# Encoder layer on eight cores: finished heads transposed by DMA, x chunks loaded from ScalarE's queue, six PSUM banks in rotation

**Trace summary.** The page is one execution under the profiler, slowest core; times in us unless marked ns, Lnnn a source line. Parts: engine busy times, 40 slices in busy tenths (PEclk is TensorE's granted clock), DMA queues, the critical chain, the costliest instruction groups (busy, mean ns, idle before and its releaser), DMA issues.

```text
span 1446.2 us, 29175 instructions; the slowest of 8 cores (1439.9 to 1446.2 us)
## 1 busy us (share of the span) xinstructions
PE 1386.8 (96%) x10883; PEld 950.7 (66%) x10883; DVE 1007.6 (70%) x1655; ACT 531.0 (37%) x977; POOL 99.9 (7%) x149
## 2 busy tenths in 40 slices
PE   4799999999999999999999999999999999999996
PEld 2344444577669667877777777777777777777745
DVE  2258377644655558688988877777787777777777
ACT  3357451489882322232232222222222222222244
POOL 1212120000000000000000000000000000000000
PEclk9999999999999999999999999999999999999999
DMA  8986314202308601444444443344444334453436
GB/s 212 184 188 204 76 34 97 53 8 62 87 4 209 112 1 30 74 83 86 74 81 88 88 85 72 75 79 88 89 88 87 73 72 77 88 102 67 76 76 222
DMA packets 45485, 132.00 MB, mean 91 GB/s; under 512 B 4641, under 2 KB 13858, under 8 KB 45218
## 3 DMA queue, kind: packets, MB, share of 16 engines
q0 software_dynamic: 25200, 90.45, 34.9%
q1 hardware_dynamic: 19858, 38.63, 8.5%
q10 hardware_dynamic: 288, 1.05, 0.2%
HBM read 212.16 MB, written 8.39 MB: 153 GB/s over the span
## 4 chain that ended last, share of the span: by engine, by line
PE 82%; DVE 7%; DMA 6%; issue 3%; ACT 2%; POOL 0%; DVEq 0%; SPq 0%; ACTq 0%; POOLq 0%
PE psum L1025 33%; PE psum L1041 17%; PE psum L641 8%; PE psum L971 5%; PE psum L728 4%; PE psum L708 3%; PE psum L1017 3%; DMA arena<-xT_own 3%; PE psum L1092 3%; PE psum L897 2%; DMA arena<-rope 1%; DMA arena<-win 1%; PE psum L766 1%; DVE arena L1696 1%; PE psum L600 1%
## 5 line engine op out<-in xcount | busy, mean ns | idle before, releaser
L1025 PE MATMUL psum<-arena 128*128 128x258 bf16 x4480 | 526.6, 273 | 6.2 <-DVE arena L1825 5.5
L1025 PEld LDWEIGHTS psum<-arena 128*128 128x128 bf16 x4480 | 435.6, 97 | 105.6 <-issue 10.4
L1041 PE MATMUL psum<-arena 128*128 128x512 bf16 x1152 | 274.5, 379 | 0.0
L1346 ACT ACTIVATE arena<-arena 128x512 f32<-128x512 f32 x120 | 98.0, 817 | 424.6 <-DVE arena L1833 205.4
L641 PE MATMUL psum<-arena 128*128 128x512 bf16 (+1 forms) x864 | 192.5, 379 | 0.5 <-DMA arena<-win 0.5
L1041 PEld LDWEIGHTS psum<-arena 128*128 128x128 bf16 x1152 | 112.2, 97 | 103.0
L641 PEld LDWEIGHTS psum<-arena 128*128 128x128 bf16 (+1 forms) x864 | 81.8, 97 | 94.0 <-issue 0.9
L1278 ACT ACTIVATE arena<-psum 128x1024 bf16<-128x1024 f32 x128 | 129.4, 1024 | 20.8 <-PE psum L708 14.8
L1782 DVE TENSOR_TENSOR arena<-psum,arena 128x512 f32<-128x512 f32 x160 | 109.7, 686 | 18.9 <-PE psum L1041 18.9
L1765 DVE SCALAR_TENSOR_TENSOR arena<-arena 128x512 f32<-128x512 f32 x120 | 89.5, 746 | 36.8 <-ACT arena L1346 36.8
L1351 ACT ACTIVATE arena<-arena 128x512 f32<-128x512 f32 x88 | 54.9, 624 | 121.1 <-DVE arena L1768 121.1
(11 more groups left out here) (167 smaller groups left out, 1440.8 us busy)
## 6 DMA issues: line engine op xcount, KB each, us to landing
arena<-wup POOLq DMA_DIRECT2D x44, 1024.0 KB, 8.6
arena<-wdn POOLq DMA_DIRECT2D x32, 512.0 KB, 9.8
arena<-xT_nat SPq DMA_DIRECT2D x16, 513.0 KB, 9.7
arena<-win POOLq DMA_DIRECT2D x4, 2048.0 KB, 21.8
arena<-xT_oth SPq DMA_DIRECT2D x16, 512.0 KB, 5.0
arena<-wout POOLq DMA_DIRECT2D x4, 2048.0 KB, 21.6
arena<-xT_own SPq DMA_DIRECT2D x14, 513.0 KB, 9.6
arena<-rope SPq DMA_DIRECT2D x34, 128.0 KB, 4.3
```

Source lines behind the costliest of these rows:

```text
L1025: m = e.matmul(group(g)[:, h, :], weights[:, k, :], tokens[:, k, 256 * h:256 * h + 258], start=first and k == 0, stop=last and k == 7, ski ...
L1041: m = e.matmul(ps(6 + n % 2), w[:, j, c0:c0 + 128], actT[:, act_slot(cbase + j), t0:t0 + 512], start=j == 0, stop=j == nch - 1)
L1346: e.activation(quad_dst(quad), quad_src(c, quad)[:, :, 1:257], AF.Identity, bias=cb[:, ch:ch + 1], scale=cw[:, 3 * ch + 1:3 * ch + 2]).the ...
```

**Timings so far.**

- time, median of 3: 1448.29 us (1447.51 to 1450.64)
- the profiled execution: 1447.69 us, span of its slowest core 1446.2 us
- busy over the span: PE 1386.8 us (96%), DVE 1007.6 us (70%), ACT 531.0 us (37%), POOL 99.9 us (7%)
- 100 to 150 us, busy of 50: PE 49.09, DVE 38.50, ACT 35.98, DMA share 0.77
- 150 to 200 us, busy of 50: PE 49.55, DVE 25.50, ACT 22.82, DMA share 0.24
- 200 to 250 us, busy of 50: PE 50.00, DVE 36.35, ACT 13.99, DMA share 0.38
- chain that ended last: PE 82%, DVE 7%, DMA 6%, issue 3%, ACT 2%

**Reference program.**

```python
u = rmsnorm(h, norm1_g[l])
proj = jnp.einsum('bsd,de->bse', u, w_in[l])     # [q | k | v | f], 2560 columns
q = axial_rope(rmsnorm(q, q_norm_g[l]), cos_r, sin_r, cos_c, sin_c)
k = axial_rope(rmsnorm(k, k_norm_g[l]), cos_r, sin_r, cos_c, sin_c)
a_out = rmsnorm(attention_group(q, k, v), attn_out_g[l])
f_out = rmsnorm(fourier_group(f, w_fmix[l]), fourier_out_g[l])
h = h + jnp.einsum('bse,ed->bsd', jnp.concatenate([a_out, f_out], -1), w_out[l])
# then a gated, convolved MLP and a last rmsnorm
```

**Modification.** Heads of full tiles are transposed from qr into qT or kT by a DMA transpose on SyncE's queue, right behind the rope load of the tile four later; only the two halo tiles (2 rows each) still go through TensorE, into a small tensor qTh. The x chunks of the other half are asked for by ScalarE in its own order of work. The ring takes six PSUM banks, and the buffers qr, VectorE's first fold and the first scores wait for the transposes' semaphores.

```diff
 def ring_bank(n):
-    return 2 + (4 + n) % 5
+    return 1 + (5 + n) % 6
...
-TAILS_AFTER = {("post", 4): (0, 1), ("f", 0): (14,), ("f", 1): (15,), ("f", 2): (16,), ("fold", 0): (31, 32),
-               ("fold", 1): (33,)}
-for _p in list(range(5, 17)) + list(range(20, 34)):
-    TAILS_AFTER[("post", _p)] = (_p - 3,)
+HALO = (16, 33)
+TAILS_AFTER = {("f", 2): (16,), ("fold", 1): (33,)}
+
+def turned_value(j):
+    return 16 * len([i for i in range(j % 4, j + 1, 4) if i not in HALO])
...
-        qT = at(R_Q, 16416, BF16, "p (h t) -> p h t", t=1026)
+        qT = at(R_Q, 16384, BF16, "p (h t) -> p h t", t=1024)
+        qTh = at(R_Q + 16384, 32, BF16, "p (h t) -> p h t", t=2)
...
 TensorE, ring_tile(n)
-                elif n < 5:
-                    e.wait_ge(s_qn, n)
+                elif n == 1:
+                    e.wait_ge(s_fevD, 3)
+                elif n < 6:
+                    e.wait_ge(s_qn, n - 1)
                 else:
-                    before, j = RING[n - 5]
+                    before, j = RING[n - 6]
...
 TensorE, scores(p)
                 if p == 0:
-                    e.wait_ge(s_tail, 34)
+                    e.wait_ge(s_fo, 12)
+                    e.wait_ge(s_tail, 2)
+                    for i in range(4):
+                        e.wait_ge(d_tr[i], turned_value(32 - (32 - i) % 4))
                 elif p == 1:
-                    e.wait_ge(s_fo, 15)
+                    e.wait_ge(s_fo, 14)
...
 ScalarE
+            def other(k):
+                e.wait_ge(s_sq, 13 + k)
+                e.wait_ge(s_xcv, 13 + k)
+                e.dma_start(out=stg[k % 4][:, 0:1024], in_=xr_d[:, k * 1024:(k + 1) * 1024]).then_inc(d_stg[k % 4], 16)
...
+                if what == ("post", 7):
+                    for k in range(4):
+                        other(k)
                 for k in OTH_AFTER.get(what, ()):
                     if k < 16:
                         square_oth(k)
+                    if 4 <= k + 3 < 16:
+                        other(k + 3)
...
 VectorE, post(p) and fold(i)
-                if p >= 4:
-                    e.wait_ge(s_trn, p - 3)
+                if p - 4 in HALO:
+                    e.wait_ge(s_trn, HALO.index(p - 4) + 1)
+                elif p >= 4:
+                    e.wait_ge(d_tr[p % 4], turned_value(p - 4))
...
                 if i == 0:
-                    e.wait_ge(s_trn, 34)
+                    e.wait_ge(s_trn, 2)
+                    for j in range(4):
+                        e.wait_ge(d_tr[j], turned_value(32 - (32 - j) % 4))
...
 SyncE
+            def turn(j):
+                if j in HALO:
+                    return
+                kind, t, hb = POSTS[j]
+                dst = kT[:, :, t * 128:(t + 1) * 128] if kind == "k" else \
+                    qT[:, 4 * hb:4 * hb + 4, t * 128:(t + 1) * 128]
+                e.wait_ge(s_qr, j + 1)
+                e.dma_start_transpose(out=dst, in_=qr[j % 4][:, 0:256 if kind == "k" else 512]).then_inc(d_tr[j % 4], 16)
+
             for p in range(1, 4):
                 rope(p + 3)
+                turn(p - 1)
             for what in RING:
                 kind, p = what
-                if kind == "post" and p + 3 < len(POSTS):
-                    rope(p + 3)
+                if kind == "post":
+                    if p + 3 < len(POSTS):
+                        rope(p + 3)
+                    turn(p - 1)
                 if what == ("post", 7):
-                    for k in range(4):
-                        other(k)
                     for to, src in ((cw, cw_d), (cb, cb_d), (hm, hm_d), (g2T, g2_d), (gFT, gF_d)):
                         e.dma_start(out=to, in_=src).then_inc(d_small, 16)
-                for k in OTH_AFTER.get(what, ()):
-                    if k + 4 < 16:
-                        other(k + 4)
```

More of the change, by code:

```diff
@@ L541, in build_program @@
         d_y = [sem(f"d_y{i}") for i in range(4)]
+        d_tr = [sem(f"d_tr{i}") for i in range(4)]
         s_xst, s_tile, s_trn, s_ab = (sem(n_) for n_ in ("s_xst", "s_tile", "s_trn", "s_ab"))
@@ L644, in tail @@
             def tail(j):
-                _, rows, heads = post_src(j)
-                if j == 0:
+                if j == HALO[0]:
                     e.wait_ge(d_id, 16)
                     e.wait_ge(s_fev, 5)
-                elif j == 1:
-                    e.wait_ge(s_fevD, 3)
                 else:
-                    e.wait_ge(s_tail, j - 1)
+                    e.wait_ge(s_tail, 1)
                 e.wait_ge(s_qr, j + 1)
[L655 to L658, removed]
+                for h in range(4):
+                    m = e.transpose(ps_bf(0)[:, h * 128:h * 128 + 2], qr[j % 4][0:2, h * 128:(h + 1) * 128],
+                                    ident[0:2, 0:2])
                 m.then_inc(s_trn, 1)
@@ L795, in halo_scores @@
                     m = e.matmul(ps(b)[:, c:c + 8].rearrange("p (h t) -> p h t", t=2),
-                                 kT[:, kv, sc * 128:(sc + 1) * 128], qT[:, 4 * kv:4 * kv + 4, 1024:1026], start=True,
+                                 kT[:, kv, sc * 128:(sc + 1) * 128], qTh[:, 4 * kv:4 * kv + 4, :], start=True,
                                  stop=True)
@@ L1211, in tail @@
             def tail(j):
[L1212 to L1217, removed]
+                hb = HALO.index(j)
+                e.wait_ge(s_trn, hb + 1)
+                e.activation(qTh[:, 4 * hb:4 * hb + 4, :],
+                             ps_bf(0)[:, 0:512].rearrange("p (h t) -> p h t", t=128)[:, :, 0:2],
                              AF.Copy).then_inc(s_tail, 1)
@@ L1998, in rope @@
                 e.dma_start(out=ropet[r % 4], in_=rope_d[row:row + 128, :]).then_inc(d_rope[r % 4], 16)
[L2000 to L2003, removed]
             for r in range(4):
```

**Effect.** New time over old: 1.0104, so slower.

The kernel is slower: 1463.75 us at the median of four executions (1463.5 to 1464.55) against 1448.64 us for the kernel before, a ratio of 1.0104 with a 95% interval from 1.0086 to 1.0121. That is 15 us. The chip has a second, slower state, and all times and ratios here are of executions outside it.

What follows compares the result with a forecast made beforehand. TensorE was taken to bound the kernel from about 76 to 276 us. Gains of 2.7 us after 158 us and 1.5 us before sum to 4.2 us, so 1448.3 - 4.2 = 1444 us, range 1438 to 1455.

Steps and rivals of the forecast that it cites:

- TensorE gains 5.4 us from 96 transposes: Projection tiles, about 76 to 276 us: 96 full transposes leave TensorE, 16 x 0.22 + 16 x 0.12 = 5.4 us.
- the later half: The changed stretch after 158 us: nothing comparable stands in the way, so 2.7 us of gain are kept.
- the earlier half: The changed stretch before 158 us: most of its half of the gain expected lost, 1.5 us allowed.
- the weight block: Tile 17's weights, asked for by GpSimd only at 140.31 us; TensorE already waits 0.45 us at 158.12.
- 1.5 us: Gain allowed before 158 us despite the wait for tile 17's weights, since x chunks load sooner.
- The x chunks leave SyncE's queue and load sooner: Before 158 us: the reason given for allowing 1.5 us of gain there.
- ScalarE now waits in its own program for VectorE: Before ScalarE asks for x chunks: a wait listed among what the change adds, with no size given.
- The way to the other side: Slow transposes delay rope rows; 32 tiles lose about half a microsecond each: about 1456 us; slower by over 0.2% 0.29.

**Why the prediction was wrong.**

It forecast 1444 us, 4 us faster; 1463.75 us were measured, 15 us slower. The main cause is the move of the x requests (the loads of the other half's x, 16 chunks of 512 KB) from SyncE to ScalarE: with them back on SyncE, and transposes by DMA and six banks kept, the kernel takes 1447.66 us, a ratio of 1.000 to the kernel before (0.997 to 1.003). With this move alone, transposes still on TensorE, it is 8 us slower. The gain that was forecast did not come either: with the move undone the kernel is no faster than before, whose median in the same round was 1445.78 us.

- TensorE gains 5.4 us from 96 transposes: right for the later half, where nothing else waits. From the last sum of squares of x to the first of the 16 fold tiles that end the ring (that part begins behind 158 us in the kernel before) TensorE took 65.5 us before (161.56 to 227.08) and takes 62.8 us now (181.54 to 244.37). That is the 2.7 us forecast for the later half.
- Most of the earlier half is lost at the weight block, and 1.5 us are kept: the loss was right, its place and size were not. With x back on SyncE, TensorE waited 4.7 to 8.8 us over the eight cores for ScalarE's squares of the other half's x, in the kernel before at most 2.0 us. Its wait for the weight block was 1.4 to 3.9 us against 0.5 to 3.4 us. A TensorE that is ahead meets the next input that is not there, and this input was asked for 3.5 us later (97.7 against 94.2 us at the median of the cores), behind transposes that SyncE holds until VectorE has written the heads. The clock also fell after the stop (granted 0.50 from 100 to 105 us on the slowest core, a tile of 5.9 us in place of 3.6 us). So even without the harmful part nothing was gained.
- "The x chunks leave SyncE's queue and load sooner", for which part of the 1.5 us was allowed: this is the step that failed. The first four were asked for sooner, at 87.6 us in place of 94.2 us at the median of the cores, yet the first square began later, at 102.6 us in place of 99.9 us. The requests met the last of a weight block and the rope rows and DMA transposes of SyncE's queue, and all of these came late: rope rows (the rotation tables) landed after 15.9 us on the slowest core, 6.4 us before. VectorE, which needs them, fell behind, and with it the whole stage. With only these four on ScalarE, and DMA transposes, the kernel was 0.81% slower. It takes both parts: with the transposes on TensorE and the same early requests, rope rows landed after 5.8 us on the slowest core and the first square began at 96.4 us; with DMA transposes and the requests on SyncE, rope rows landed after 6.9 us. The Trainium skill ("DMA: Bandwidth & Descriptors", section "Issuing engines are not separate DMA queues") says that transfers of all issuing engines run on the same 16 DMA engines and interleave; the trace agrees in so far as x on a queue of its own slowed the rope rows of SyncE's queue, but only beside the transposes.
- "ScalarE now waits in its own program for VectorE": named, and given no price. It is the second half of the cause. A chunk's request waits until VectorE has read the buffer; on SyncE that wait held up only other requests, on ScalarE it holds up the norms and squares that VectorE and TensorE need next. With only the later twelve requests on ScalarE the kernel was 0.54% slower and TensorE waited 13.6 us for squares on the slowest core, against 7.5 us with all requests on SyncE. In the changed kernel the longest such wait was 11.15 us, since VectorE was late already, and TensorE stood still for 11.21 us behind it.
- The way to the other side, by which "a transpose takes several times as long as a plain load of its size" and the rope rows queue behind it, to about 1456 us: right that rope rows come late, wrong about why. Between 186 and 245 us, where little else loads, transposes of 64 and 128 KB land after 2.5 us at the median and rope rows of 128 KB after 2.2 us; and the transposes without the moved requests left the time at 1447.66 us.

What stays open: why rope rows, transposes and x slow one another so much when x has a queue of its own. On the slowest core of the changed kernel the DMA engines were busy all the time from 100 to 110 us (share 1.08) and moved 125 GB/s, where they had moved 283 GB/s at a share of 0.89; how much of that is the transposes' packets, and how much the rope rows' place behind transposes in SyncE's queue, was not tried. Nor was what the six banks do alone. That the early requests alone, without DMA transposes, cost nothing is read from rope rows and first squares, not from a time of its own.

**What to carry to other kernels.**

A DMA request that has to wait belongs on an engine with nothing else to do: put into the program of a computing engine, its wait for a third engine stops work that others need. Even there it stands behind the waits ahead of it: with transposes ahead of them on SyncE the x requests came 3.5 us later. A request made earlier is not yet a gain: the same early request brought the first square 3.5 us sooner without DMA transposes and 2.7 us later beside them, so look at the landing times of all transfers in the window. And before counting what a busy engine saves, look up which input it would reach next and when that input arrives.

**What the runs showed of the hardware.**

A DMA transpose from SBUF to SBUF of 64 or 128 KB landed about as fast as a plain load of 128 KB when little else was in flight (2.5 against 2.2 us at the median, 186 to 245 us of the changed kernel), but its issue held SyncE for 1.17 us at the median, against 0.33 us for a rope row. The Trainium skill ("Advanced Engine Details and Errata", section "X-Bar Transpose (TRN2)") says that transposes are as fast as regular DMAs, and these landing times agree to 0.3 us.

Between 70 and 112 us of the changed kernel the same transfers took 17.1 us (transposes) and 15.9 us (rope rows) at the median on its slowest core. With only the first four x chunks asked for by ScalarE, the cores of one execution differed by a factor of nearly three (5.8 to 16.5 us for a rope row), with the stretch from the first projection tile of the ring to the attention following (196.8 to 214.9 us).
